# Order of the passes in a matmul unit: the high and the low half of the activations in alternation per block, or one after the other over all blocks

## The chip, the cores and the metric

The kernel runs on the 8 cores of one Trainium2 chip. Each core computes 256 of the 2048 token positions; the cores exchange nothing. The metric is device time in microseconds of the slowest core. Three runs of the kernel before gave 575.07, 576.52 and 577.12 us; the median is 576.52.

## The reference, cut to what matters

One layer of a streaming encoder trunk in float32: a normalised input goes through one wide projection, a gated spatial mixer and a gated recurrence, two projections back, an output projection, and a gated feed-forward network with a causal convolution of width 3.

```python
h = _rmsnorm(x, mix_norm[l])
z = h @ w_in[l]                                   # 1024 -> 5120 columns
u, v, q, f, i, og, gates = _split_cols(z, IN_SIZES)
a = _gmlp_branch(gelu(u), gelu(v), ...)
b = _hgrn2_branch(q, f, i, og, ...)               # recurrence over the whole sequence
y = sigmoid(gate_a) * (a @ w_br_gm[l]) + sigmoid(gate_b) * (b @ w_br_hg[l])
x = x + y @ w_out[l]
h = _rmsnorm(x, ffn_norm[l])
x = x + _conv_ffn(h, w_up[l], conv_w[l], conv_b[l], w_down[l])   # 1024 -> 5632, 2816 -> 1024
return _rmsnorm(x, final_norm)
```

Every `@` here is a product of float32 matrices, and they are nearly all of the work.

## The kernel before, in words

**Three products for one.** TensorE multiplies float32r here, a float32 of reduced precision. So each operand is split into a high part (a float32r copy, written by ScalarE) and a low part (the value less the high part, written by VectorE), and a product is three: high weights by high activations, high weights by low activations, low weights by high activations. The fourth is left out.

**Units.** The weights come in 127 units of 128x8x128 elements (512 KB): one output column group of 128 and eight blocks (k = 0 to 7) of 128 rows. Eight units stay in SBUF (`res_hi`, `res_lo`): four for the forget columns, four for the values. The other 119 are streamed: SP loads one into one of three `raw` buffers, ScalarE writes `w_hi` (L428), VectorE writes `w_lo` (L743), four buffers of each. For most units TensorE runs the helper `three` (from L1235): a first loop over the blocks with high weights, two matmuls in each block (L1241 with the high activations, L1242 with the low), then, after a wait for the low weights, a second loop with one matmul per block (L1248). All matmuls of a unit add into one PSUM bank. Each matmul instruction is preceded by a weight load of its own.

**Which units.** A core walks through 8 tiles of 256 positions (n = 0 to 7) for the recurrence; the last is its own. In each tile there are four forget columns (`forget_column`, `three` with 256 moving columns) and the values (L1354 to L1356, loops of their own with 512 moving columns, not in `three`). The first forget column of tile 0 has its own loop (L1308 to L1314). After the tiles come the columns q, og, u and 16 gates (`column`, 258 moving columns: the core's 256 positions and two before), 8 branch units (two calls of `three` with four blocks each), 8 output units (two of them cut in seven blocks and one), 44 up units of the feed-forward network (units 0 and 5 in a loop of their own, L1588 to L1590) and 24 down units (256 columns; 8, 7 and 7 blocks).

**Waits inside the loop.** Only the first forget column (h = 0) of the tiles 1 to 7 gives `three` an argument `ready`: a wait in front of the high matmul of every block. It is for the low activations:

```python
def input_ready(n):
    if n < RAW_TILES:
        return lambda k: (hx_lo_made, n * KD + k + 1)
    return lambda k: (hlo_made, 2 * (n - RAW_TILES) + 1 + k // (KD // 2))
```

In tile 1 (RAW_TILES is 2) VectorE makes them block by block (L776). From tile 2 on it makes them in two halves of four blocks (L802), so the blocks 0 to 3 wait for the first half and 4 to 7 for the second. All other callers wait ahead of `three`, or with `wait_lo` between the two loops. The order on every engine is the order of the instructions as written; there is no planner. A unit's last matmul signals its end, which frees its weight buffers and lets ScalarE or VectorE read the bank.

Of the kernel before, what the change touches and what calls it, by code (L numbers as in the profile page):

```python
# [137 lines left out]
def build(nc, x_t, w_units, par, masks_in, ident_in, gm_wt, ln_b, gm_bs, out):  # L138
# [1096 lines left out]
    def _(pe):  # L1235
        def three(dst, hi, lo, rhs_hi, rhs_lo, ks, first=True, last=True, wait_lo=None, ready=None, between=None):

            for n, k in enumerate(ks):
                if ready:
                    pe.wait_ge(*ready(k))  # L1240
                pe.matmul(dst, hi[:, k, :], rhs_hi(k), start=first and n == 0, stop=False)  # L1241
                pe.matmul(dst, hi[:, k, :], rhs_lo(k), start=False, stop=False)  # L1242
            if wait_lo:
                pe.wait_ge(lo_made, wait_lo)
            if between:
                between()
            for n, k in enumerate(ks):
                mm = pe.matmul(dst, lo[:, k, :], rhs_hi(k), start=False, stop=last and n == len(ks) - 1)  # L1248
            return mm
# [12 lines left out]
        def column(n, m):  # L1262

            bank_free(n)
            hi, lo, made = stream(m)
            three(bank[n % 2][:, 0:W], hi, lo, lambda k: h_hi[:, k, MAIN], lambda k: h_lo[:, k, MAIN], range(KD),
                  wait_lo=made).then_inc(col_done, 1)
# [29 lines left out]
        def forget_column(n, h, between=None):  # L1297
            c = col_f(n, h)
            b = c % 2 if n else FIRST_BANKS[h]
            if n:  # L1300
                bank_free(c)
            pe.wait_ge(hi_made, RES_F + h + 1)
            if n == 0 and h == 0:

                hi, lo = res_hi[RES_F], res_lo[RES_F]
                for k in range(KD):
                    pe.wait_ge(hx_hi_made, k + 1)
                    pe.matmul(bank[0][:, 0:T], hi[:, k, :], h_hi[:, k, half(0)], start=k == 0, stop=False)  # L1308
                    pe.wait_ge(hx_lo_made, k + 1)
                    pe.matmul(bank[0][:, 0:T], hi[:, k, :], h_lo[:, k, half(0)], start=False, stop=False)  # L1310
                    if k == 1:
                        pe.wait_ge(lo_made, RES_F + 1)
                    for j in range(k + 1) if k == 1 else (k,) if k else ():
                        mm = pe.matmul(bank[0][:, 0:T], lo[:, j, :], h_hi[:, j, half(0)], start=False, stop=j == KD - 1)  # L1314
                mm.then_inc(col_done, 1)
                return
            three(bank[b][:, 0:T], res_hi[RES_F + h], res_lo[RES_F + h], lambda k: h_hi[:, k, half(n)],
                  lambda k: h_lo[:, k, half(n)], range(KD), wait_lo=RES_F + h + 1,
                  ready=input_ready(n) if h == 0 else None, between=between).then_inc(col_done, 1)
# [220 lines left out]
        for c in range(KD):  # L1540
            b = 2 + c % 2 * 2
            if c >= 2:
                pe.wait_ge(branch_used, c - 1)
            hi, lo, made = stream(U_BRANCH + c)
            pe.wait_ge(lo_made, made)
            three(bank[b][:, 0:W], hi, lo, lambda k: b_hi[:, k, :], lambda k: b_lo[:, k, :], range(NH))
            three(bank[b + 1][:, 0:W], hi, lo, lambda k: a_hi[:, k - NH, :], lambda k: a_lo[:, k - NH, :],
                  range(NH, KD)).then_inc(branch_done, 1)
# [173 lines left out]
```

## Time and profile before

| | |
|---|---|
| median of 3 runs | 576.52 us (575.07 to 577.12) |
| profiled execution | 576.25 us; span of its slowest core (core 1) 574.5 us |
| TensorE matmuls busy | 557.5 us, 97% of the span, 4240 instructions |
| TensorE weight loads busy | 534.4 us, 93%, 4240 instructions |
| VectorE, ScalarE busy | 432.4 us (75%), 311.2 us (54%) |
| HBM | 74.88 MB read, 132 GB/s over the span |

The profile tells of one execution, on its slowest core unless a core is named. Matmuls are pipelined: one that is listed with 0.28 us follows the one before it after 0.11 to 0.12 us, so the distance between starts is the pace, and the listed duration is not. Where a row merges eight matmuls of one line, its duration is seven distances and one duration. The groups by line count overlapping time of the same line once.

### The profile page before, as it was taken

Reading aid. Unit: us, or ns where it says so; the run is one execution under the profiler, and the core shown is the slowest. Engines: PE = TensorE matmul, PEld = TensorE weight load, DVE = VectorE, ACT = ScalarE, POOL = GpSimd, SP = SyncE. Lnnn points to the kernel's source line nnn. Section 1 sums busy time; section 2 is a strip of 40 time slices with the busy share of each in tenths; the row PEclk is TensorE's granted clock in tenths of the full one; section 3 lists DMA queues with packets and bytes.
Section 4 is the critical chain, followed back from the end, with each engine's and each line's share of the span. In section 5 each row is a group of like instructions: output and inputs, shape, how many; then the busy total and the mean of one; then the engine's idle time right before and its main releaser. Section 6 shows DMA issues by size and latency. Waiting matters only on the chain.

```text
span 574.5 us, 10447 instructions; the slowest of 8 cores (572.3 to 574.5 us)
## 1 busy us (share of the span) xinstructions
PE 557.5 (97%) x4240; PEld 534.4 (93%) x4240; DVE 432.4 (75%) x776; ACT 311.2 (54%) x483; POOL 1.7 (0%) x8
## 2 busy tenths in 40 slices
PE   2999999999999999999999999999999999999995
PEld 2989989898989989989999999999999999999995
DVE  3699996876959465855857978789999888886552
ACT  4785555464635114436428564656777666657541
POOL 1000000000000000000000000000000000000000
PEclk9999999999999999999999999999999999999998
DMA  7963123030300002464332565554567555557652
GB/s 198 297 193 113 36 76 94 18 111 2 111 0 2 1 1 72 139 191 148 113 111 84 180 214 165 168 184 147 180 213 214 185 187 181 184 161 225 216 148 74
DMA packets 27712, 76.61 MB, mean 133 GB/s; under 512 B 2320, under 2 KB 10768, under 8 KB 27664
## 3 DMA queue, kind: packets, MB, share of 16 engines
q1 hardware_dynamic: 27664, 75.94, 42.8%
q8 instruction: 34, 0.56, 0.4%
q14 instruction: 14, 0.11, 0.1%
HBM read 74.88 MB, written 1.05 MB: 132 GB/s over the span
## 4 chain that ended last, share of the span: by engine, by line
PE 96%; DMA 1%; DVE 1%; ACT 0%; issue 0%; DVEq 0%; SPq 0%; ACTq 0%
PE bank L1241 23%; PE bank L1242 23%; PE bank L1248 23%; PE bank L1354 5%; PE bank L1356 5%; PE bank L1355 5%; PE bank L1390 2%; DMA raw<-w_units 1%; PE bank L1464 1%; PE bank L1369 1%; PE bank L1449 1%; PE bank L1448 1%; PE bank L1450 1%; PE bank L1308 0%; PE bank L1314 0%; PE bank L1310 0%
## 5 line engine op out<-in xcount | busy, mean ns | idle before, releaser
L743 DVE TENSOR_TENSOR w_lo<-raw,w_hi 128x1024 fp32r<-128x1024 f32 x116 | 141.4, 1221 | 69.1 <-ACT w_hi L428 69.0
L428 ACT ACTIVATE w_hi<-raw 128x1024 fp32r<-128x1024 f32 x116 | 122.5, 1057 | 72.0 <-PE bank L1248 40.5
L1241 PE MATMUL bank<-h_hi,w_hi 128*128 128x258 f32 x528 | 129.3, 282 | 0.0
L1242 PE MATMUL bank<-h_lo,w_hi 128*128 128x258 f32 x528 | 128.9, 282 | 0.0
L1241 PEld LDWEIGHTS bank<-h_hi,w_hi 128*128 128x128 f32 x528 | 99.6, 189 | 0.1
L1242 PEld LDWEIGHTS bank<-h_lo,w_hi 128*128 128x128 f32 x528 | 99.6, 189 | 0.1
L1248 PE MATMUL bank<-h_hi,w_lo 128*128 128x258 f32 x528 | 74.1, 282 | 0.0
L1248 PEld LDWEIGHTS bank<-h_hi,w_lo 128*128 128x128 f32 x528 | 67.7, 189 | 0.0
L1241 PE MATMUL bank<-h_hi,res_hi 128*128 128x256 f32 x248 | 61.5, 286 | 0.0
L1242 PE MATMUL bank<-h_lo,res_hi 128*128 128x256 f32 x248 | 60.0, 280 | 0.0
L1241 PEld LDWEIGHTS bank<-h_hi,res_hi 128*128 128x128 f32 x248 | 47.0, 190 | 0.0
L1242 PEld LDWEIGHTS bank<-h_lo,res_hi 128*128 128x128 f32 x248 | 47.0, 190 | 0.0
L1354 PE MATMUL bank<-res_hi,h_hi 128*128 128x512 f32 x112 | 44.3, 395 | 0.0
L1356 PE MATMUL bank<-res_lo,h_hi 128*128 128x512 f32 x112 | 44.2, 395 | 0.0
L1355 PE MATMUL bank<-res_hi,h_lo 128*128 128x512 f32 x112 | 44.2, 394 | 0.0
L1242 PE MATMUL bank<-g_lo,w_hi 128*128 128x256 f32 x176 | 41.1, 276 | 0.0
L1241 PE MATMUL bank<-g_hi,w_hi 128*128 128x256 f32 x176 | 41.1, 276 | 0.0
L1165 DVE SCALAR_TENSOR_TENSOR conv<-bank,params,conv 128x256 f32<-128x256 f32 x78 | 37.5, 481 | 2.0 <-ACT conv L679 0.6
L1248 PE MATMUL bank<-h_hi,res_lo 128*128 128x256 f32 x248 | 34.1, 279 | 0.0
L1242 PEld LDWEIGHTS bank<-g_lo,w_hi 128*128 128x128 f32 x176 | 33.0, 188 | 0.0
L1241 PEld LDWEIGHTS bank<-g_hi,w_hi 128*128 128x128 f32 x176 | 33.0, 188 | 0.0
L1248 PEld LDWEIGHTS bank<-h_hi,res_lo 128*128 128x128 f32 x248 | 31.3, 188 | 0.0
(277 smaller groups left out, 1001.0 us busy)
## 6 DMA issues: line engine op xcount, KB each, us to landing
raw<-w_units SPq DMA_DIRECT2D x119, 512.0 KB, 4.2
x_in<-x_t SPq DMA_DIRECT2D x7, 1024.0 KB, 8.0
staged<-w_units SPq DMA_DIRECT2D x5, 512.0 KB, 11.3
x_in<-x_t SPq DMA_DIRECT2D x4, 256.0 KB, 9.2
out<-fin SPq DMA_DIRECT2D x4, 256.0 KB, 2.5
masks<-masks_in SPq DMA_DIRECT2D x1, 512.0 KB, 11.4
gm_w<-gm_wt SPq DMA_DIRECT2D x1, 256.0 KB, 15.3
lnb_row<-ln_b SPq DMA_DIRECT2D x1, 256.0 KB, 10.5
```

Source lines behind the costliest of these rows:

```text
L428: act.activation(dst[:, :, :], src[:, :, :], ACT.Copy).then_inc(hi_made, 1)
L743: dve.tensor_tensor(lo[:, :, :], place_of(u)[0][:, :, :], hi[:, :, :].bitcast(F32), ALU.subtract).then_inc(lo_made, 1)
L1165: op = dve.scalar_tensor_tensor(out=buf[:, :], in0=up_column(n)[:, tap:T + tap], scalar=par_col(C_CW + 2 * KF * tap + f + j * KF), in1=buf ...
L1241: pe.matmul(dst, hi[:, k, :], rhs_hi(k), start=first and n == 0, stop=False)
L1242: pe.matmul(dst, hi[:, k, :], rhs_lo(k), start=False, stop=False)
L1248: mm = pe.matmul(dst, lo[:, k, :], rhs_hi(k), start=False, stop=last and n == len(ks) - 1)
L1354: pe.matmul(dst, hi, res_hi[u][:, cols, :], start=k == 0, stop=False)
L1355: pe.matmul(dst, lo, res_hi[u][:, cols, :], start=False, stop=False)
L1356: mm = pe.matmul(dst, hi, res_lo[u][:, cols, :], start=False, stop=k == KD - 1)
L1369: mm = pe.transpose(bank[4 + g][:, i * P:(i + 1) * P], keys[:, h, b * P:(b + 1) * P], ident[:, :])
L1390: mm = pe.matmul(bank[6][:, cols], kd_tok[:, h, b * P:(b + 1) * P], i_tok[:, b, cols], start=b == 0, stop=b == BLK - 1)
L1448: pe.matmul(bank[2 + c][:, :], h_hi[:, k, at], hi[:, cols, :], start=k == 0, stop=False)
```

## The change

The first loop of `three` is cut in two: all high matmuls, then all low ones. Every matmul keeps its operands, its bank and its weight load. The waits of `ready` stay in the first of the two loops, ahead of the high matmuls. A call with a single block issues what it issued before.

```diff
             for n, k in enumerate(ks):
                 if ready:
                     pe.wait_ge(*ready(k))
                 pe.matmul(dst, hi[:, k, :], rhs_hi(k), start=first and n == 0, stop=False)
+            for k in ks:
                 pe.matmul(dst, hi[:, k, :], rhs_lo(k), start=False, stop=False)
             if wait_lo:
                 pe.wait_ge(lo_made, wait_lo)
```

## Rows read from the trace of the kernel before

**Rows 1.** The page's chain that ended last: shares of the span, by engine, by line.
```profile
PE 96%; DMA 1%; DVE 1%; ACT 0%; issue 0%; DVEq 0%; SPq 0%; ACTq 0%
PE bank L1241 23%; PE bank L1242 23%; PE bank L1248 23%; PE bank L1354 5%; PE bank L1356 5%; PE bank L1355 5%; PE bank L1390 2%; DMA raw<-w_units 1%; PE bank L1464 1%; PE bank L1369 1%; PE bank L1449 1%; PE bank L1448 1%; PE bank L1450 1%; PE bank L1308 0%; PE bank L1314 0%; PE bank L1310 0%
```

**Rows 2.** The waits of TensorE: total us, times, longest us.
```profile
PE bank L1308 <- ACT res_hi L428: 10.2, 1, 10.2
...
PE bank L1600 <- DVE sumc_lo L1131: 0.4, 1, 0.4
```

**Rows 3.** The page's groups: busy us, mean ns | idle before.
```profile
L1241 PE MATMUL bank<-h_hi,w_hi 128*128 128x258 f32 x528 | 129.3, 282 | 0.0
L1242 PE MATMUL bank<-h_lo,w_hi 128*128 128x258 f32 x528 | 128.9, 282 | 0.0
...
L1242 PEld LDWEIGHTS bank<-h_lo,w_hi 128*128 128x128 f32 x528 | 99.6, 189 | 0.1
L1248 PE MATMUL bank<-h_hi,w_lo 128*128 128x258 f32 x528 | 74.1, 282 | 0.0
...
L1242 PE MATMUL bank<-h_lo,res_hi 128*128 128x256 f32 x248 | 60.0, 280 | 0.0
...
L1242 PE MATMUL bank<-g_lo,w_hi 128*128 128x256 f32 x176 | 41.1, 276 | 0.0
...
L1248 PE MATMUL bank<-h_hi,res_lo 128*128 128x256 f32 x248 | 34.1, 279 | 0.0
```

**Rows 4.** The groups by line and shape, TensorE: the down units' second loop.
```profile
L1248 PE MATMUL bank<-g_hi,w_lo 128*128 128x256 f32 x176 | 23.9, 276 | 0.0
```

**Rows 5.** The timeline of TensorE, one up unit: start us, us, instruction.
```profile
434.39 0.28 PE L1241 MATMUL bank<-h_hi,w_hi 128*128 128x258 f32 x1
434.51 0.28 PE L1242 MATMUL bank<-h_lo,w_hi 128*128 128x258 f32 x1
...
436.31 1.13 PE L1248 MATMUL bank<-h_hi,w_lo 128*128 128x258 f32 x8
437.28 0.28 PE L1241 MATMUL bank<-h_hi,w_hi 128*128 128x258 f32 x1
```

**Rows 6.** The timeline, forget column 0 of tile 2.
```profile
63.46 2.35 DVE L802 TENSOR_TENSOR h_lo<-h_f,h_hi 128x1024 fp32r<-128x1024 f32 x2
...
65.22 0.36 PE L1241 MATMUL bank<-h_hi,res_hi 128*128 128x256 f32 x1
65.42 0.28 PE L1242 MATMUL bank<-h_lo,res_hi 128*128 128x256 f32 x1
...
66.25 0.28 PE L1241 MATMUL bank<-h_hi,res_hi 128*128 128x256 f32 x1
```

**Rows 7.** The same, its weight loads.
```profile
65.66 0.19 PEld L1241 LDWEIGHTS bank<-h_hi,res_hi 128*128 128x128 f32 x1
```

**Rows 8.** The timeline, forget column 0 of the tiles 1 and 3.
```profile
34.53 3.25 DVE L776 SCALAR_TENSOR_TENSOR h_lo<-x_in,params,h_hi 128x256 fp32r<-128x256 f32 x8
...
38.82 0.47 PE L1241 MATMUL bank<-h_hi,res_hi 128*128 128x256 f32 x1
...
85.40 2.35 DVE L802 TENSOR_TENSOR h_lo<-h_f,h_hi 128x1024 fp32r<-128x1024 f32 x2
...
90.65 0.36 PE L1241 MATMUL bank<-h_hi,res_hi 128*128 128x256 f32 x1
```

**Rows 9.** The timeline of core 0, tile 0.
```profile
20.72 1.10 PE L1248 MATMUL bank<-h_hi,res_lo 128*128 128x256 f32 x8
```

**Rows 10.** The timeline of core 1, tile 0, two stretches.
```profile
16.91 0.41 PE L1241 MATMUL bank<-h_hi,res_hi 128*128 128x256 f32 x1
17.12 0.41 PE L1242 MATMUL bank<-h_lo,res_hi 128*128 128x256 f32 x1
...
21.55 1.07 PE L1248 MATMUL bank<-h_hi,res_lo 128*128 128x256 f32 x8
```

**Rows 11.** The view of the cores: span and mean granted TensorE clock.
```profile
die 0 (median of its cores): 573.7 us, clock 0.996
die 1 (median of its cores): 572.5 us, clock 0.995
```

## The prediction

> **What bounds the kernel now.** I read the chain that ended last first, because it says which engine's work the end hangs on. It is TensorE for 96% of the span, and the three lines of the helper `three` have 23% each [rows 1]. Then the waits of TensorE: there are four, from 10.2 us at the first matmul down to 0.4 at the norm before the feed-forward network, of which the longest and the shortest are shown [rows 2]. The two between stand at L1628 and L1625, in the last few microseconds, and none at a line of `three`. So the kernel is bound by how fast TensorE passes its matmuls, one behind the other, and the question is what the new order does to that pace and to the waits inside the loop.
>
> How many matmuls move: the groups of L1241 are 528 (66 units by 8 blocks), 248 (31 by 8) and 176 (down units) [rows 3], and with branch (64), output (64) and early up units (32) 1112 pairs. All 1112 high and 1112 low matmuls stay; only their order within a unit changes.
>
> **Part 1: the repeated weights.** Now the same block of high weights is needed twice running; after the change every matmul has other weights than the one before. If the second of a pair gained from this, its distance to the first would be shorter. The trace has a loop in which the weights change at every matmul, L1248, beside a loop in which they change at every second, so both orders can be priced in the same stages. From the groups: 66 passes of L1248 are busy 74.1 us, 1.123 us each, of which 0.282 are the last matmul, so seven distances are 0.841 us: 120.1 ns. L1242 of the same units: 128.9/66 = 1.953 us, less 0.282 is 1.671 us for fourteen distances: 119.4 ns; L1241, from 129.3: 119.8 ns [rows 3]. The resident units: L1248 34.1/31 = 1.100, less 0.279, by 7: 117.3 ns; L1242 60.0/31 = 1.935, less 0.280, by 14: 118.2 ns [rows 3], in which stand the slower first microseconds. The down units (24 passes, 152 distances within them): L1248 (23.9 - 24 x 0.276)/152 = 113.7 ns; L1242 (41.1 - 6.6)/304 = 113.4 ns [rows 3, 4]. One unit by its starts says the same: 434.39 to 436.31 is 16 matmuls in 1.92 us, 120.0 ns, and 436.31 to 437.28 eight in 0.97 us, 121 ns with the step to the next unit [rows 5]. So alternating weights cost -0.9 to +0.7 ns a matmul against repeated ones.
>
> The loads are there in full already: 528 weight loads stand at L1242, 189 ns each [rows 3], so the second of a pair loads again what is loaded. The Trainium skill (TensorE: Matmul & The Clock Gate, step-by-step under Part 2) speaks for keeping the weights: weights typically stay put, and the separate instruction lets one load once and multiply repeatedly. By that rule the change would throw a saving away; by the rows there is none to throw away, since the kernel loads for every matmul.
>
> The term: as bounds, 0.7 ns on the 1056 first-loop matmuls of the 66 units is +0.7 us; 0.3 ns on 352 down matmuls +0.1; 0.9 ns less on the 496 of the resident units -0.4. Together -0.4 to +0.8 us. I take 0, since the starts within a unit and most of the groups differ by less than 0.5 ns and in both directions.
>
> **Part 2: the waits of `ready`.** They stand ahead of the high matmuls, which now come twice as soon: the block k is asked for k distances after the start of the unit and no longer 2k. Seven units have them, the first forget column of the tiles 1 to 7. Tile 1: VectorE ends the last low block at 37.78 us, TensorE begins at 38.82 [rows 8]; nothing can wait. Tile 3: the low halves are done at 87.75, TensorE begins at 90.65, 2.9 us later [rows 8]; the tiles 4 to 7 repeat this pattern, none with less room. Tile 2 is the tight one. Its low halves take 2.35 us from 63.46, so the second is done at 65.81. The unit begins at 65.22; the block 4 now comes at 66.25 [rows 6] and has 0.44 us to spare. After the change it comes after four matmuls: its weight load would take the place that the fifth has now, 65.66 [rows 7], its matmul that of the fifth matmul, about 65.78. The half that it waits for lands at 65.81. So TensorE stands for 0.03 us (if the matmul alone waited) to 0.15 us (if the load does) plus the way of the signal, which no row gives alone; and the pipeline starts anew, which from the first two starts of this unit costs 0.20 less 0.12 = 0.08 us [rows 6]. Bounds 0 and 0.4 us; I take 0.2 us, near the sum of 0.12 and 0.08. Behind the waiting matmul the whole of TensorE's queue is late by this, and as TensorE is the chain, it stays to the end.
>
> **Part 3: all other waits.** The wait for the low weights stands behind the same 16 matmuls as before. The waits for the high weights, for a free bank and for the activations stand ahead of the unit. The unit's last matmul is the same, so the signals that free `w_hi`, `w_lo`, `h_hi` and the banks come when they came; ScalarE, VectorE, SP's loads and their order see no change. SP and POOL get no other instruction. The cost is 0, and what hides it isn't cover but identity. If the pace shifts by a nanosecond, the unit end moves by 0.02 us.
>
> **The sum.** 576.25 us (574.5 of it the span) + 0 + 0.2 + 0 = 576.45 us. The profiled execution lies 0.27 us under the median of the runs shown; against the median the same sum gives 576.7. I take 576.6 us, no change that can be measured: about 0.3% (1.7 us) is what a measurement of this kernel tells from none.
>
> **The rivals.**
>
> A, slower: the down units lose their fast pace. The same shape of 256 columns runs at two paces: 113.5 ns in the down units, 117.3 in the resident ones [rows 3, 4], and even the same line in the same stage differs by core: eight of L1248 in tile 0 take 1.10 us on core 0, (1.10 - 0.28)/7 = 117 ns, and 1.07 on core 1, 113 ns [rows 9, 10]. What chooses the pace I can't read from the trace. If the order of operands has a part in it, the 528 down matmuls going to the slow pace cost 528 x 3.8 ns = 2.0 us: 578.6 us. It decides from 1.5 us on, some 400 of the 528. Against it: in every stage L1248, with its steady order of operands, and the pairs have the same pace.
>
> B, faster: the same in the other direction. The high and low matmuls of the resident units (496) and of the 258-column units (528 + 64 + 64 + 32 pairs, 1376 matmuls) come to a pace 3.8 ns shorter: 1872 x 3.8 = 7.1 us less, 569.5 us; the resident units alone 1.9 us less, 574.7. For it only that the fast pace exists; against it the same as in A.
>
> C, slower: the second of a pair does gain something now that L1248 gets elsewhere (it reads the high activations in order, as the new loops will). Then the new loops would cost at most the worst difference of part 1 over all 2224 matmuls, 0.7 ns: 1.6 us, 578.2 us, just within no change by its size and over it with the wait of part 2. For it the 119.4 against 120.1 ns; against it the resident units' sign.
>
> D, slower: the clock. If a change of weights weighs on the clock, there are more of them now in the first loop, two thirds of a unit. Both dies have a granted clock of 0.995 and more [rows 11], that is the level of 2.4 GHz; the pace at 1.2 GHz stands at the start, 0.21 us a matmul of 256 columns [rows 10]. Ten microseconds at it would do the work of 10 x 0.12/0.21 = 5.7 and cost 4.3 us: 580.9 us. Against it: during L1248 the weights change each time already, and its matmuls aren't slower. 
>
> E: tile 2's wait is longer than I take it, by a slower core whose half lands later: up to 1 us, 577.3 us; within no change.
>
> **How the numbers follow.** My forecast with E and the smaller sizes of C: 0.80. A and the full C 0.08, D 0.03, B 0.07, and 0.02 for a slower case that I don't see. So faster 0.07, same 0.80, slower 0.13. The likeliest case's own range, from the bounds of the parts (-0.4 to +1.2) and the spread of a median, is 575.5 to 577.9. For 8 in 10 I reach a little toward A and B: 575.2 to 578.4.
>
> **What would show it.** Right: L1241 has a row of eight matmuls in 1.1 us and L1242 another; the busy time of each 258-column group falls from 129 to about 74 us as its matmuls now follow each other, without any gain in time; the distances stay at 113, 118 and 119 to 120 ns; in tile 2 one gap of about 0.2 to 0.3 us stands before the fifth high matmul, named as a wait for L802. Wrong: another pace in a whole stage, a granted clock under 0.99, a wait at a second place.

## The result, and the profile after

The changed kernel takes 577.51 us in the median of 20 runs (from 576.28 us on), the kernel before 576.74 us in 20 runs that stand beside them. The ratio is 1.0016, with a 95% interval of 1.0009 to 1.0023: slower by 0.5 to 1.3 us, inside the 0.3% that the prediction called no change, but not zero. (A few executions of either kernel, over 600 us, had one or both dies at a lower granted clock, down to 0.82 in the mean of a core; the ratio leaves them out.) The profiled execution took 577.45 us, with a span of 575.6 us on core 5.

The page's chain, with the line numbers of the changed kernel: L1241 is the high pass, L1243 the low pass, L1249 the pass with the low weights.

```profile
PE 96%; DMA 2%; DVE 1%; ACT 0%; SPq 0%; issue 0%; DVEq 0%; ACTq 0%
PE bank L1241 23%; PE bank L1249 23%; PE bank L1243 23%; PE bank L1355 5%; PE bank L1357 5%; PE bank L1356 5%; PE bank L1391 2%; DMA x_in<-x_t 2%; PE bank L1465 1%; PE bank L1370 1%; PE bank L1450 1%; PE bank L1451 1%; PE bank L1449 1%; PE bank L1328 0%; PE bank L1334 0%; PE bank L1329 0%
```

The shares are those of [rows 1]: TensorE still sets the end, one matmul behind the other. The groups show that the change did what it says:

```profile
L1241 PE MATMUL bank<-h_hi,w_hi 128*128 128x258 f32 x528 | 74.2, 283 | 0.0
L1249 PE MATMUL bank<-h_hi,w_lo 128*128 128x258 f32 x528 | 73.8, 282 | 0.0
L1243 PE MATMUL bank<-h_lo,w_hi 128*128 128x258 f32 x528 | 73.8, 282 | 0.0
```

In [rows 3] two of these three were 129 us. No time was gained by that: the matmuls of one line now overlap each other where they used to overlap those of the other line. The number to read is again (busy time of a pass less one duration) through seven: 74.2/66 = 1.124, less 0.283, by 7: 120.2 ns. It was 119.8 from L1241 before. Here, then, the prediction's pace holds.

It doesn't in the branch units. From the start of their first matmul to the start of the first output matmul, before (core 1, timeline of TensorE):

```profile
332.57 0.29 PE L1241 MATMUL bank<-b_hi,w_hi 128*128 128x258 f32 x1
...
333.54 0.64 PE L1248 MATMUL bank<-b_hi,w_lo 128*128 128x258 f32 x4
...
355.61 0.28 PE L1241 MATMUL bank<-y_hi,w_hi 128*128 128x258 f32 x1
```

and after (core 5):

```profile
333.31 0.66 PE L1241 MATMUL bank<-b_hi,w_hi 128*128 128x258 f32 x4
333.81 0.65 PE L1243 MATMUL bank<-b_lo,w_hi 128*128 128x258 f32 x4
334.29 0.66 PE L1249 MATMUL bank<-b_hi,w_lo 128*128 128x258 f32 x4
...
356.89 0.29 PE L1241 MATMUL bank<-y_hi,w_hi 128*128 128x258 f32 x1
```

That is 23.04 us against 23.58, for the same 192 matmuls: 120.0 ns from start to start against 122.8. No wait stands between them: from the second unit on, the single distances go from 114 to 123 ns before and from 117 to 126 ns after. The last loop has a part in it, though the change doesn't touch its instructions (four of them 0.64 us before, 0.66 after).

And the interruption of tile 2 is there, on core 5 as forecast for core 1:

```profile
64.11 2.35 DVE L802 TENSOR_TENSOR h_lo<-h_f,h_hi 128x1024 fp32r<-128x1024 f32 x2
...
65.82 0.53 PEld L1241 LDWEIGHTS bank<-h_hi,res_hi 128*128 128x128 f32 x4
...
65.84 1.39 PE L1241 MATMUL bank<-h_hi,res_hi 128*128 128x256 f32 x8
...
66.51 0.53 PEld L1241 LDWEIGHTS bank<-h_hi,res_hi 128*128 128x128 f32 x4 [0.16 <-DVE h_lo L802]
```

The two halves of the low activations, begun at 64.11, are ready at 66.46. The fifth weight load stands idle for 0.16 us and starts at 66.51, 0.05 us behind them. The matmuls show two longer distances: on the eight cores the one before the fifth matmul is 0.21 to 0.24 us and the one behind it 0.22 to 0.23 us, where 0.11 to 0.12 us stood before. So about half of the loss is the wait, and half is what the stream takes to come back to its pace.

For the whole kernel I took, on every core, the starts of the first matmuls of each stage. "Recurrence" is from the bias matmuls (L1404 in the kernel before) to the first streamed unit, "up" to the first down unit, "down" to the start of the last down matmul. Within a kernel the cores agree to 0.05 us but where a range stands. Not in the table are the 26 to 29 us ahead of the recurrence, with the first loads, and the 8.2 to 8.8 us behind the last down matmul; these vary from core to core.

| stage, us | before | after | difference of medians |
|---|---|---|---|
| recurrence | 180.10 to 180.23 | 180.34 to 180.44 | +0.19 |
| columns, mixers, gates | 114.66 | 114.66 | 0.00 |
| branch | 23.04 | 23.57 | +0.53 |
| output | 23.16 | 23.08 | -0.08 |
| up | 127.57 | 127.63 | +0.06 |
| down | 59.73 | 59.73 | 0.00 |

The sum is +0.70 us; the medians of the runs differ by 0.77. So the starts place a difference that is near the limit of a timing: nearly all of it is the branch stage and tile 2.

### The profile page after: what moved, and what is told of

Its sections match the earlier page's. It is cut to its first block, busy times and chain, and to the rows that moved or that the text cites. A ratio compares the mean times of both kernels' runs of the same rounds, so it can differ in the third digit from the quotient of the medians.

```text
span 575.6 us, 10447 instructions; the slowest of 8 cores (573.6 to 575.6 us)
## 1 busy us (share of the span) xinstructions
PE 558.3 (97%) x4240; PEld 535.0 (93%) x4240; DVE 432.3 (75%) x776; ACT 311.5 (54%) x483; POOL 1.7 (0%) x8
## 4 chain that ended last, share of the span: by engine, by line
PE 96%; DMA 2%; DVE 1%; ACT 0%; SPq 0%; issue 0%; DVEq 0%; ACTq 0%
PE bank L1241 23%; PE bank L1249 23%; PE bank L1243 23%; PE bank L1355 5%; PE bank L1357 5%; PE bank L1356 5%; PE bank L1391 2%; DMA x_in<-x_t 2%; PE bank L1465 1%; PE bank L1370 1%; PE bank L1450 1%; PE bank L1451 1%; PE bank L1449 1%; PE bank L1328 0%; PE bank L1334 0%; PE bank L1329 0%
## 5 line engine op out<-in xcount | busy, mean ns | idle before, releaser
L1241 PE MATMUL bank<-h_hi,w_hi 128*128 128x258 f32 x528 | 74.2, 283 | 0.0
L1249 PE MATMUL bank<-h_hi,w_lo 128*128 128x258 f32 x528 | 73.8, 282 | 0.0
L1243 PE MATMUL bank<-h_lo,w_hi 128*128 128x258 f32 x528 | 73.8, 282 | 0.0
L1241 PEld LDWEIGHTS bank<-h_hi,w_hi 128*128 128x128 f32 x528 | 67.9, 189 | 0.2
L1249 PEld LDWEIGHTS bank<-h_hi,w_lo 128*128 128x128 f32 x528 | 67.7, 189 | 0.0
L1243 PEld LDWEIGHTS bank<-h_lo,w_hi 128*128 128x128 f32 x528 | 67.7, 189 | 0.0
L1241 PE MATMUL bank<-h_hi,res_hi 128*128 128x256 f32 x248 | 36.1, 287 | 0.0
L1249 PE MATMUL bank<-h_hi,res_lo 128*128 128x256 f32 x248 | 34.2, 279 | 0.0
L1243 PE MATMUL bank<-h_lo,res_hi 128*128 128x256 f32 x248 | 34.2, 279 | 0.0
L1241 PEld LDWEIGHTS bank<-h_hi,res_hi 128*128 128x128 f32 x248 | 31.8, 190 | 0.2 <-DVE h_lo L802 0.2
L1249 PEld LDWEIGHTS bank<-h_hi,res_lo 128*128 128x128 f32 x248 | 31.4, 188 | 0.0
L1243 PEld LDWEIGHTS bank<-h_lo,res_hi 128*128 128x128 f32 x248 | 31.3, 188 | 0.0
L1357 PEld LDWEIGHTS bank<-res_lo,h_hi 128*128 128x128 f32 x112 | 21.0, 187 | 5.2
L1356 PEld LDWEIGHTS bank<-res_hi,h_lo 128*128 128x128 f32 x112 | 21.0, 187 | 4.8
L1355 PEld LDWEIGHTS bank<-res_hi,h_hi 128*128 128x128 f32 x112 | 21.0, 187 | 4.8
```

The lines of the kernel that those rows point to most:

```text
L1355: pe.matmul(dst, hi, res_hi[u][:, cols, :], start=k == 0, stop=False)
L1356: pe.matmul(dst, lo, res_hi[u][:, cols, :], start=False, stop=False)
L1357: mm = pe.matmul(dst, hi, res_lo[u][:, cols, :], start=False, stop=k == KD - 1)
```

## The experiments

Three theories stood against each other. **S**: the time is where the table has it. **W**: other weights ahead of every matmul cost a little everywhere. **N**: it is spread. What makes the branch stage sensitive was then the second question: **P**, the places in SBUF where the moving blocks start (branch, output and up activations have 1032 bytes from block to block, the columns 2048, the down units 1024), or **G**, the short calls of four blocks and the change of bank between them. Stage lengths below are medians of the 8 cores.

**One part alone: the branch units.**

```diff
-                pe.matmul(dst, hi[:, k, :], rhs_lo(k), start=False, stop=False)
+                if len(ks) != NH:
+                    pe.matmul(dst, hi[:, k, :], rhs_lo(k), start=False, stop=False)
+            for k in (ks if len(ks) == NH else ()):
+                pe.matmul(dst, hi[:, k, :], rhs_lo(k), start=False, stop=False)
```

> Only the two calls of four blocks in the eight branch units run one pass after the other; all other units alternate as before. Theory S (the time came from a slower pace of the branch stage, and from the wait in tile 2): from the first b matmul to the last a matmul of the branch stage 23.45 us instead of 22.92, the distance 122.8 ns instead of 120, all other stages as before; total +0.5 us (ratio 1.0009). Rival W (a changed weight ahead of every matmul costs a little everywhere): the branch units are 8 of 133 calls, so about a fourteenth of the whole excess of 0.9 us, under 0.1 us. Rival N (the excess is spread of the measurement): no stage differs from before by more than 0.05 us.

Measured: ratio 1.0011 (1.0001 to 1.0020), branch 23.57 us, every other stage as before. On core 4 it was 23.91 us, and the trace has a wait there that the other cores don't have, for VectorE to free a bank:

```profile
343.86 0.54 PEld L1241 LDWEIGHTS bank<-b_hi,w_hi 128*128 128x128 f32 x4 [0.25 <-DVE br_a L1101]
```

W and N fall: eight units carry three quarters of the excess of 0.70 us.

**One part alone: the first forget columns** (the same edit with `ready is not None`).

> Only the first forget column of the tiles 1 to 7 (with the waits inside the loop) runs one pass after the other. Theory S: one interruption in tile 2, about 0.1 us more at the block 4 and a slower second distance behind it, 0.2 us in all on the cores where the second half of the low activations lands late; the tiles 1 and 3 to 7 without any; all other stages as before. Rival W: 7 units without a measurable change, no interruption.

Measured: recurrence 180.43 us, the others as before. On five cores the trace lists one wait of weight loads on L802, of 0.2 us, in tile 2; on the other three no wait is listed, but there too the high pass of that unit is longer (1.40 us on core 6, as on core 5 of the changed kernel, where eight matmuls behind a plain one should take 7 x 0.118 + 0.08 + 0.28 = 1.19). No other unit shows one. One run: 577.4 us.

**The cause of the interruption taken away.** The high pass needs the high activations only, and these are there earlier.

```diff
-                    pe.wait_ge(*ready(k))
+                    pe.wait_ge(*ready(k, True))       # hx_hi_made or hhi_made
                 pe.matmul(dst, hi[:, k, :], rhs_hi(k), start=first and n == 0, stop=False)
             for k in ks:
+                if ready:
+                    pe.wait_ge(*ready(k, False))      # hx_lo_made or hlo_made
                 pe.matmul(dst, hi[:, k, :], rhs_lo(k), start=False, stop=False)
```

> The changed kernel, but the waits inside the loop are two: the high pass waits for the high activations (which ScalarE has written earlier), the low pass for the low ones. Theory S: the interruption in tile 2 is gone, the branch stage stays at 23.45 us; 0.2 us less than the changed kernel, 0.6 us more than before. A rival in which the waits as such cost (there are now sixteen in such a unit and no longer eight): the first forget column of each tile becomes longer, by some 10 ns a wait 0.08 us a tile, 0.5 us in all.

Measured: 577.13 us, ratio 1.0009 (0.9999 to 1.0018); recurrence 180.23 us as before, branch 23.57. The high pass of the unit in tile 2 on core 5, 1.39 us in the changed kernel, is now

```profile
65.66 1.19 PE L1241 MATMUL bank<-h_hi,res_hi 128*128 128x256 f32 x8
```

Twice the waits cost nothing; what cost was one wait in front of the wrong matmul.

**Everything but these two.**

> One pass after the other everywhere except in the branch units and in the first forget columns with waits, which alternate as before. Theory S: 0.75 us less than the changed kernel; against before only the up units are left, 38 x 24 matmuls by 0.15 ns, about +0.1 us, ratio 1.000 to 1.0003. Rival W: nearly the whole excess stays, +0.8 us, ratio 1.0014.

Measured: 576.37 us, ratio 1.0000 (0.9991 to 1.0009). Recurrence 180.23, branch 23.04, output 23.05, up 127.64, down 59.73 us. In this kernel nearly nine tenths of the moved matmuls (992 of 1112 pairs) run one pass after the other, with other weights each time, and it is as fast as before. That ends W.

**The spacing of the branch blocks, with either order.** 1088 bytes (17 times 64) and no longer 1032.

```diff
-    b_hi, b_lo = (place(n, [P, NH, W], F32R, at_qr + i * NH * COL) for ...)
+    b_hi, b_lo = (place(n, [P, NH, 272], F32R, at_qr + i * NH * 272 * 4)[:, :, 0:W] for ...)
```

and the same for a_hi and a_lo.

> The order of before; the four blocks of the branch activations (a and b, high and low) now start 1088 bytes apart and no longer 1032, so that each block starts at the same place within 64 bytes. Theory P (the pace of a matmul with 258 columns depends on where its moving operand starts, and the order of the blocks sets which starts follow each other): the branch distances lose their pattern of twelve unequal values and come to the 119.0 ns of the column units, whose blocks are 2048 bytes apart; the stage 22.85 us instead of 23.04 (192 distances). Rival G (the short calls of four blocks and the change of bank between them set the pace): the stage stays at 23.04 us.

> The same spacing of 1088 bytes, with the changed order everywhere. Theory P: the branch stage is as long as in the run with the alternating order and this spacing, 22.85 us, and the 0.53 us of the changed order are gone there. Rival G: it stays 0.53 us longer than with the alternating order.

Measured: 23.16 us with the alternating order, 23.05 with the passes (576.47 and 576.55 us, one run each). The first branch unit of the second, core 6:

```profile
332.87 0.65 PE L1243 MATMUL bank<-b_hi,w_hi 128*128 128x258 f32 x4
333.36 0.65 PE L1247 MATMUL bank<-b_lo,w_hi 128*128 128x258 f32 x4
333.84 0.64 PE L1253 MATMUL bank<-b_hi,w_lo 128*128 128x258 f32 x4
...
335.76 0.64 PE L1243 MATMUL bank<-b_hi,w_hi 128*128 128x258 f32 x4
```

332.87 to 335.76 is one unit of 24 matmuls in 2.89 us, 120.4 ns each; in the changed kernel a unit is 2.95. G falls: calls, banks and order are those of the changed kernel, only the places differ, and the 0.53 us are gone. But of P only this much is shown, that the places matter. Its reason, the start within 64 bytes, missed: with 1088 bytes all blocks start alike in that, and I had expected 119.0 ns and equality, yet the distances are 120.6 and 120.0 ns, still unequal within a call (116 to 125 ns), and here the passes are the shorter order. In the column units, 2048 bytes apart, they are unequal too, 116 to 122 ns.

**Another order of the blocks.** Only the low pass of the branch units runs backwards, spacing 1032.

> Only the branch units run one pass after the other, and the low pass goes through its blocks backwards (3, 2, 1, 0), with the spacing of before. Weights still change at nearly every matmul. Theory P: another order of the starts, so another length of the stage than 23.57 us and than 23.04; which one it can't say. Rival G, and a rival in which the passes as such cost: 23.57 us again.

Measured: branch 23.25 us, between the other two. So a pass by itself doesn't cost 0.53 us; which block follows which does matter. (At the turn of the two passes block 3 now comes twice running, so one weight block in twelve matmuls is repeated; the columns and the down units show no gain from a repeated one.)

**A second place: the down units at 1032 bytes**, alternating and in passes (256 of 258 columns used).

> The order of before. In the down units, where the blocks of the activations g start 1024 bytes apart, they now start 1032 bytes apart (256 columns used of 258), as those of the branch, output and up units do. Theory P (the order of the passes changes the pace only where successive blocks start at changing places within 64 bytes; at 2048 bytes, the resident units and the columns, and at 1024, the down units, the stages of both orders were equal to 0.01 us): the down stage leaves its 59.73 us and shows unequal distances in a pattern. Rival G (short calls or changed banks, not the spacing, made the branch stage sensitive): the stage stays at 59.73 us.

> The same spacing of 1032 bytes in the down units, with the changed order everywhere. Theory P: a down stage of another length than in the run with the alternating order and this spacing, by 0.1 us or more; branch 23.57 us as in the changed kernel. Rival G: both down stages equal, 59.73 us.

Measured: 62.98 and 62.90 us, against 59.73 for both orders at 1024 bytes. The groups of the low-weights pass in the changed kernel and in the one with the new spacing:

```profile
L1249 PE MATMUL bank<-g_hi,w_lo 128*128 128x256 f32 x176 | 23.9, 276 | 0.0
```

```profile
L1251 PE MATMUL bank<-g_hi,w_lo 128*128 128x256 f32 x176 | 24.9, 282 | 0.0
```

The new spacing makes the stage 3.2 us longer, 5%, and dependent on the order, by 0.08 us, a little less than the 0.1 that I had put as the least. Its distances go from 112 to 127 ns, where they were 113 to 117. Not all of the 3.2 us need be the price of 1032 bytes: the next runs show that this stage can take 62.07 us with its 1024 bytes, when it loses its fast pace. Against that pace 62.98 us is 0.9 longer, and no run parts the two.

On core 0 of the alternating kernel the branch stage, which is untouched there, took 23.55 us and not 23.04. That is no other pace but a wait, again for VectorE to free a bank; behind it the distances are those of before, 120.0 ns a matmul.

```profile
339.75 0.19 PEld L1241 LDWEIGHTS bank<-b_hi,w_hi 128*128 128x128 f32 x1 [0.41 <-DVE br_a L1101]
```

**Other layouts, to be faster than both.** First 1088 bytes for branch, y and h2, in the order of before.

> The order of before, with 1088 bytes from block to block for the branch activations, for y (output units) and for the normalised h2 (38 of the up units). Theory P: the distances come to 119.0 ns in these stages; branch 22.85 us, output 22.85 instead of 23.16, the up stage shorter by 38 x 24 x 0.8 ns = 0.7 us; together about 1.2 us less than before, ratio 0.998. Rival G: branch and the others as before, ratio 1.000.

Measured: 580.36 us, ratio 1.0063 (1.0050 to 1.0076), the opposite of what I had expected. Output 23.21 and up 128.67 us, 1.1 longer; and the down stage 62.07 us on all eight cores, 2.34 longer, though none of its instructions or addresses had changed.

Then h2 in the very place and spacing of the columns' h: `h2_hi, h2_lo = h_hi[:, :, MAIN], h_lo[:, :, MAIN]`.

> The order of before; the normalised activations h2 of 38 up units take the place and spacing that h has in the columns (2048 bytes from block to block, 258 columns from byte 1016 on). Strong form of theory P (a layout has its pace): the distances come to the 119.04 ns of the columns, the stage from the first up unit to the first down unit 126.85 us instead of 127.55, the down stage 59.73; 0.7 us less than before, ratio 0.9988. Weak form (the layout has an influence, but the matmuls before and the other engines have one too): another length, and the down stage may go to its other pace, 62.07 us, as it did when h2 had 1088 bytes.

Measured: up 126.8 us, the 0.75 us less that were expected; but the down stage is 59.75 us on cores 0, 1, 4, 6 and 7 and 62.07 on 2, 3 and 5, within one execution. The groups of core 1 and of core 2:

```profile
L1248 PE MATMUL bank<-g_hi,w_lo 128*128 128x256 f32 x176 | 23.9, 276 | 0.0
```

```profile
L1248 PE MATMUL bank<-g_hi,w_lo 128*128 128x256 f32 x176 | 24.7, 281 | 0.0
```

Same code, same addresses, same granted clock (0.996 and 0.995), two paces: (23.9 - 24 x 0.276)/152 = 113.7 ns and (24.7 - 24 x 0.281)/152 = 118.1 ns (over all 528 matmuls of the stage 113.4 and 117.8). Since the slowest core is what counts, the kernel is 578.11 us, ratio 1.0018 (1.0008 to 1.0028): 0.75 us won on every core, and 2.3 lost on those that fall to the slow pace.

**The changed order, mended:** split waits and 1088 bytes in the branch.

> The changed order everywhere, with the two separate waits of the earlier run and with 1088 bytes between the blocks of the branch activations. From the stages measured so far: the interruption of 0.2 us gone, branch 23.05 us instead of 23.57, output 23.06 to 23.08, up 127.63; in all 0.7 us less than the changed kernel and within 0.05 us of before, ratio 1.000. The rival that the changed order costs in itself: 0.5 us or more stay.

Measured: 576.56 us, ratio 0.9994 (0.9986 to 1.0003); recurrence 180.23, branch 23.05, output 23.06, up 127.63, down 59.73 us. Both losses of the change are gone, and what is left is as fast as the kernel before. None of these kernels is shown faster than it.

## Why the prediction was right, and where it was not

The forecast was 576.6 us and no change that can be measured; measured were 577.5 us and +0.16%. The verdict holds, and the way it was reached holds in its main step: TensorE's pace decides, and repeated weights gain nothing. One term was mis-sized, and that it stayed small was luck in part. The steps one by one.

**What bounds the kernel**: right. What the stages of TensorE gained or lost in the kernels that followed came out in the time: with 1088 bytes everywhere the stages add up to 3.6 us more, and the ratio of 1.0063 is 3.6 us.

**Part 1, the repeated weights**: the mechanism was right (columns, resident and down units equal in both orders to 0.01 us), the term was mis-sized. I took 0, with -0.4 to +0.8 us as ends; it is +0.51 (branch +0.53, output -0.08, up +0.06). The step that failed is pricing the new order by L1248 over the large groups of [rows 3], and applying that price to the branch units, whose 64 pairs stood in no row that I used. It also took the pace of a loop as a thing of its own. It isn't: in the branch stage L1248 itself became slower, 0.64 to 0.66 us for four matmuls, because of what now runs ahead of it. The rows of a stage can't price another sequence in the same stage to better than some 2%. Here is the luck: had the 66 units taken on the 2.8 ns of the branch units, it would have been 66 x 24 x 2.8 ns = 4.4 us, outside the range, and nothing in my working told the two groups apart. Rival C had the size (up to 1.6 us) and the wrong reason: nothing was lost at the second of a pair.

**Part 2, the waits**: right in place, size and cause. Forecast one gap in tile 2 ahead of the fifth high matmul, 0.2 us; measured +0.19 in the median core. The weight load waits, not the matmul alone; of my two readings it was the longer. The terms were near too: 0.12 for the wait and 0.08 for the new start, and the two longer distances are about 0.10 us each over the pace. The other six units had no wait, as forecast.

**Part 3, all other waits**: right. TensorE's list has the same waits as before, and one more in the first units of core 5 for a late first load, 1.3 us at L1309. That line is not in `three`, and the stage before the recurrence varies from 26.5 to 28.9 us over the cores of the two kernels. It bears on single executions, not on the comparison.

**Rival A**, the down units at their slow pace, didn't come with this change: 59.73 us on all cores. But its effect is real, and the sum was near: I had put 2.0 us on it, and two other layouts brought 2.3. **Rival B** didn't come. **Rival D** neither: 0.995 and 0.996 for the dies. The Trainium skill (TensorE: Matmul & The Clock Gate, Part 1) has 13/16 for all-core dense matmuls; the profiled executions of all these kernels disagree, at 0.994 or more on every core.

Of what I said would prove me wrong, "another pace in a whole stage" did happen, in one stage of 23 us; it was too small to move the verdict.

## What to carry to other kernels

When one engine is the chain, measure the starts of its stages, not the total: a change of 0.1% that no single timing can tell is then split among its causes. When one core's stage is longer than the others', look first whether a wait stands in it. When a loop that interleaves two operands is cut in two, move each wait to the operand that it is for; a wait for the low half in front of the high pass was a fourth of this loss. And a pace of matmuls measured in a neighbouring loop is good to about 2% only: the order of the operands' places in SBUF has its own price.

## What the runs showed of the hardware that I had not expected

The distance between matmuls of 256 or 258 columns at the full granted clock is not one number. It was 113.3 ns (down), 117.8 (resident), 119.0 (columns), 119.9 to 120.7 (up, output and branch before) and 122.8 (branch after), without a wait between them. The Trainium skill (TensorE: Matmul & The Clock Gate, Back-to-back issue gap) gives N/2.4 + 2.5 ns for an isolated step, by which an estimate is 110 ns at 258 columns and 109 at 256, and says itself that loads and matmuls together set the pace of a real stream. No stage of these traces reaches either: the shortest are 119.0 and 113.3 ns.

Spacing the blocks of the moving operand 1032 bytes apart and not 1024 made the down stage 5% longer; up to 2.3 of the 3.2 us may be the loss of its fast pace. For the same units run at either of two paces, 113.3 or 117.8 ns, with the same instructions, addresses and clock, on different cores of one execution. The down stage, in which no wait stands, keeps its pace to its end. What chooses it is open. The layout of the stage ahead has a part in it (no core, all eight, or three of eight, by the spacing of h2); the order of the passes had none in the down stage.

A short wait can change it too, as the unit with the wait in tile 2 shows. On core 7 of the changed kernel the distances are 118 ns ahead of the wait and 113 behind it; on core 1 of the kernel with only the first forget columns in passes it is the other way round. In the four kernels that have this wait the pace changed across it on 6 of 32 cores, in both directions; in the ten that don't have it, the unit kept one pace on all 80. The low pass, right behind the wait, on the cores 1 and 7 of the changed kernel:

```profile
66.09 1.10 PE L1243 MATMUL bank<-h_lo,res_hi 128*128 128x256 f32 x8
```

```profile
66.71 1.07 PE L1243 MATMUL bank<-h_lo,res_hi 128*128 128x256 f32 x8
```

I didn't test whether something short ahead of a stage could bring the fast pace. In the 31 resident units, at 117.8 ns on nearly all cores, it would be worth 31 x 24 x 4.5 ns = 3.3 us, an estimate from the two paces: more than all that was moved here.
